# 384 dense token columns in place of 448 in an expert layer, with 192 tokens served by row gathers

## What was changed

64 of the dense tokens become gathered ones. For them 128 slots are folded to 64: each token is put on two partitions (`h_ext`, 64 tokens twice), which take one half of its 128 slots each, so the gathers go from 128 to 192 in each half, and the results of the two partitions are summed by a matmul with a doubled identity in the last stage. The dense width `ND` goes from 448 to 384. The merge stage turns the 64 tokens and stores them (`ext_dram`); the first-search results, so far loaded whole, are loaded tile by tile into two buffers; the second search of the new tile is the fifth, with its indices and gates put on the two partition halves by small DMAs (`fold_extra`).

```diff
-ND = 448
-NSP = T - ND
+ND = 384
+NX = T - P - ND
+GX = P // NX
 NTB = ND // TB
-COLS = (ND, 0, P, 2 * P, 3 * P)
+COLS = (T - P, 0, P, 2 * P, ND)
...
-FIRST, DOUBLE, DOTS = 14, (48, 64), 6
+FIRST, DOUBLE = 20, (48, 64)
+DOTS, EARLY, LATE = 7, 15, 124
...
-FIRST_PARTS = (0, 5, 12, 24, 36)
+FIRST_PARTS = (0, 6, 20, 36, 64)
-TURNED = (12, 24, 36, 48)
+TURNED = (18, 32, 48)
+FOLD = 76
+NDOT = P + NX
...
+def dots_by(s):
+
+    first = EARLY - DOTS + 1
+    if s <= EARLY:
+        return max(s - DOTS + 1, 0)
+    return min(NDOT, first + ((s - EARLY) * (NDOT - first) + LATE - EARLY - 1) // (LATE - EARLY))
+
+
+def adds_of(r):
+
+    n = r * NDOT // P
+    return [(m, m // 3 * 2 + m % 3 if m % 3 < 2 else P + m // 3) for m in range(n, (r + 1) * NDOT // P)]
...
+            def load_tile(i):
+                if i >= 2:
+                    sp.wait_ge(hits_used, i - 1)
+                for part, src in ((val, S["val_dram"]), (idx_f, S["idx_dram"])):
+                    sp.dma_start(part[i % 2], src[:, i * HX * TK:(i + 1) * HX * TK]).then_inc(tile_in[i % 2], 16)
+
+            def fold_extra():
+                sp.wait_ge(ext_ready, 1)
+                for x in range(GX):
+                    part, slots = slice(x * NX, (x + 1) * NX), slice(x * NX, (x + 1) * NX)
+                    sp.dma_start(e_idx[part, P:NDOT], res_flat[1][0:NX, slots].bitcast(U32)).then_inc(ext_folded, 16)
+                    sp.dma_start(e_gate[part, P:NDOT], res_flat[2][0:NX, slots]).then_inc(ext_folded, 16)
...
-                for k in dots_of(s):
-                    token_dot(k)
+                for n in range(dots_by(s - 1), dots_by(s)):
+                    token_dot(n)
...
                 add(r, 0)
-                token_add(r)
+                for m, at_n in adds_of(r):
+                    token_add(m, at_n)
...
             for c in range(KC):
-                mm = pe.transpose(ps_tok[c // 4][:, c % 4, :], tok[:, c * P:(c + 1) * P], ident[:])
+                pe.transpose(ps_tok[c // 4][:, c % 4, :], tok[:, c * P:(c + 1) * P], ident[:])
+                mm = pe.matmul(ps_ext[c // H][:, c % H, :], ext[:, c * P:(c + 1) * P], both[:], start=True, stop=True)
...
+                step(dve.tensor_tensor(extra[:], ps_ext[n // 2][:, 4 * n % H:4 * n % H + 4, :],
+                                       gate[:, c4, 0:1].broadcast_to([P, 4, NX]), ALU.mult))
+                step(dve.tensor_tensor(x[:, c4, ND:T - P], x[:, c4, ND:T - P], extra[:], ALU.add))
```

More of the change, by code:

```diff
@@ L1631, in merge_and_query @@
         h_tok = x[:, 0:4, 0:4 * P]
+        h_ext = h[0:NX, 0:4, 0:4 * P]
         HX = 2 * PH
@@ L1660, in merge_and_query @@
         tok_turned, tok_copied = sem("tok_turned"), sem("tok_copied")
+        ext_turned, ext_copied = sem("ext_turned"), sem("ext_copied")
         ident_clear, ident_ready = sem("ident_m_clear"), sem("ident_m_ready")
@@ L1692, in _ @@
                     load(i + NW + 1, u)
+            sp.wait_ge(ext_copied, 2)
+            sp.dma_start(S["ext_dram"].rearrange("p (a n) -> p a n", a=4), h_ext).then_inc(x_out, 16)
             sp.wait_ge(found, HX)
@@ L1697, in _ @@
             sp.dma_start(S["tok_dram"].rearrange("p (a n) -> p a n", a=4), h_tok).then_inc(x_out, 16)
-            sp.wait_ge(x_out, 64)
+            sp.wait_ge(x_out, 80)
         @block.scalar
@@ L1744, in _ @@
                 act.activation(h_hi[:, c, :], h[:, c, :], ACT.Copy).then_inc(h_hi_done, 1)
+            act.wait_ge(tok_turned, 1)
+            act.wait_ge(ext_turned, 2)
+            act.wait_ge(h_lo_done, 4)
+            for part, turned in enumerate((ps_out[1], ps_s)):
+                act.activation(h_ext[:, 2 * part:2 * part + 2, :], turned[0:NX], ACT.Copy).then_inc(ext_copied, 1)
             def copy_out(i):
@@ L1798, in turn_tokens, with turn_extra @@
                 for c in range(H):
-                    mm = pe.transpose(ps_norm[:, c // 4, (c % 4) * P:(c % 4 + 1) * P], h[:, part * H + c, ND:T], ident[:])
+                    mm = pe.transpose(ps_norm[:, c // 4, (c % 4) * P:(c % 4 + 1) * P], h[:, part * H + c, T - P:T], ident[:])
                 mm.then_inc(tok_turned, 1)
+            def turn_extra(part, out):
+                for c in range(H):
+                    mm = pe.transpose(out[0:NX, c // 4, (c % 4) * P:(c % 4 + 1) * P], h[:, part * H + c, ND:ND + NX],
+                                      ident[:])
+                mm.then_inc(ext_turned, 1)
             pe.wait_ge(std_done, 3)
@@ L1806, in _ @@
             turn_tokens(0)
+            turn_extra(0, ps_out[1])
+            turn_extra(1, ps_s)
             def scores(i, u, first):
@@ L1822, in queries @@
                     pe.wait_ge(out_read[u], i + NW)
+                    if first and u == 1:
+                        pe.wait_ge(ext_copied, 2)
                     for k in range(KC):
@@ L2012, in experts @@
         raw = [sb(f"raw{n}", [P, D]) for n in range(2)]
-        hi = [sb("part_hi", [P, KC, P], F32R)[:], h_hi[:, :, ND:T]]
-        lo = [sb("part_lo", [P, KC, P], F32R)[:], h_lo[:, :, ND:T]]
+        h_ext = S["h_ext"]
+        hi = [sb("part_hi", [P, KC, P], F32R)[:], h_hi[:, :, ND:ND + P]]
+        lo = [sb("part_lo", [P, KC, P], F32R)[:], h_lo[:, :, ND:ND + P]]
         wt = [sb(f"wt{n}", [P, ND]) for n in range(2)]
@@ L2018, in experts @@
         rows = [sb(f"exp_row{n}", [P, D]) for n in range(NG)]
-        tok_a, tok_w = sb("tok_a", [P, P]), sb("tok_w", [P, P])
-        sel = sb("sel", [P, 3, (NTT - 1) * P])
+        tok_a, tok_w = sb("tok_a", [P, NDOT]), sb("tok_w", [P, NDOT])
+        sel, half_sel = sb("sel", [P, 3, ND]), sb("half_sel", [P, 2, P])
         number, tot = sb("number_sel", [P, TK]), sb("tot_sel", [P, PH])
@@ L2036, in experts @@
         cand = of_at(PH * TK * TK)
-        val = of_at(NTT * HX * TK)
+        val = [of_at(HX * TK) for n in range(2)]
         top, diff = heads(of_at(PK)), heads(of_at(PK))
@@ L2041, in experts @@
         hit = [x.rearrange("p (h a b) -> p h a b", h=PH, a=TK) for x in hit]
-        idx_f = of_gates(NTT * HX * TK)
+        idx_f = [of_gates(HX * TK) for n in range(2)]
         count = of_gates(P)
@@ L2046, in experts @@
         colm = [of_acc(Q * P).rearrange("p (j t) -> p j t", j=Q) for n in range(2)]
[L2047 to L2053, removed]
+        pos_flat, half_flat = of_at(PK), [half_sel[:, n, :] for n in range(2)]
+        pos, half = heads(pos_flat.bitcast(U32)), [heads(x.bitcast(U32)) for x in half_flat]
+        half_f = [heads(of_at(PK)), heads(pos_flat)]
+        res_flat = [of_gates(PK) for n in range(3)]
+        res = [heads(x) for x in res_flat]
+        ident = tok_w[:, 0:P]
+        val_of = lambda i: val[i % 2].rearrange("p (x t) -> p x t", x=HX)
+        idx_of = lambda i: idx_f[i % 2].rearrange("p (x t) -> p x t", x=HX)
         ps_u = [ps(f"ps_u{n}", [P, 512]) for n in range(2)]
@@ L2067, in experts @@
         tok_in, tok_gelu, tok_gated = sem("tok_in"), sem("tok_gelu"), sem("tok_gated")
-        tops_in, e_ready = sem("tops_in"), sem("e_ready")
+        tops_in, tile_in, e_ready = sem("tops_in"), [sem(f"tile_in{n}") for n in range(2)], sem("e_ready")
+        ext_ready, ext_folded = sem("ext_ready"), sem("ext_folded")
         top_done, e_done, hits_found, hits_done, hits_used, res_part = (
@@ L2108, in load_gates @@
                     sp.wait_ge(g_out[x], 16 * NTB // 2)
+                sp.wait_ge(ext_folded, 32 * GX)
                 sp.dma_start(gates[:].rearrange("p b j t -> p (b j t)"),
                              S["gates_dram"][g].rearrange("p b n -> p (b n)")).then_inc(gates_in, 16)
-            sp.dma_start(val, S["val_dram"]).then_inc(tops_in, 16)
-            sp.dma_start(idx_f, S["idx_dram"]).then_inc(tops_in, 16)
+            def load_tile(i):
[9 more added lines that the diff above has]
+                    sp.dma_start(e_gate[part, P:NDOT], res_flat[2][0:NX, slots]).then_inc(ext_folded, 16)
+            load_tile(0)
             load(0)
             load(1)
+            load_tile(1)
             sp.dma_start(number[:], I["number"]).then_inc(tops_in, 16)
@@ L2118, in _ @@
             sp.dma_start(h_tok[:], S["tok_dram"]).then_inc(tok_in, 16)
+            for x in range(GX):
+                sp.dma_start(h_ext[x * NX:(x + 1) * NX, :], S["ext_dram"]).then_inc(tok_in, 16)
             for s in range(NK):
                 load(s + 2)
+                for i in range(2, NTT):
+                    if s == FIRST_PARTS[i - 2] + NPART + 2:
+                        load_tile(i)
+                if s == FOLD:
+                    fold_extra()
                 if s:
@@ L2125, in _ @@
                         store_gates(k)
-                if s == DOUBLE[1]:
+                if s == FOLD + 1:
                     load_a(0)
@@ L2142, in _ @@
         def _(pool):
+            adds = [at_n for r in range(NK) for m, at_n in adds_of(r)]
             def gather(n):
@@ L2145, in gather @@
                     pool.wait_ge(row_used, n - NG + 1)
-                table = I["peer_u"] if n < P else I["peer_v"]
```

(76 more changed lines are left out.)

10 lines of the change are left out of this document (2 added, 8 removed).

## The program it belongs to

```python
def peer_ffn(h, w_q, subkeys, exp_u, exp_v):        # h: 576 tokens x 2048
    q = (tb @ w_q).reshape(PEER_BLOCK, 8, 2, 128)
    s = jnp.einsum('thxd,hxnd->thxn', q, subkeys)   # 8 heads, 2 halves, 128 keys
    sv, si = lax.top_k(s, 16)                       # first search
    cand_s = sv[:, :, 0, :, None] + sv[:, :, 1, None, :]
    cand_i = si[:, :, 0, :, None] * 128 + si[:, :, 1, None, :]
    top_s, top_j = lax.top_k(cand_s, 16)            # second search
    e = jnp.take_along_axis(cand_i, top_j, axis=-1) # 8 x 16 experts a token
    g = jax.nn.softmax(top_s, axis=-1)
    a = jax.nn.gelu(jnp.einsum('thkd,td->thk', exp_u[e], tb))
    return jnp.einsum('thk,thkd->td', g * a, exp_v[e])
```

## Where the time went without the edit

| quantity | value |
|---|---|
| time, median of 3 runs (lowest to highest) | 4586.01 us (4562.85 to 4587.26) |
| the profiled execution's own time | 4559.46 us |
| its span | 4557.7 us |
| TensorE matmul busy | 4022.9 us, 88% |
| VectorE busy | 2567.3 us, 56% |
| ScalarE busy | 1280.5 us, 28% |
| GpSimd busy | 586.4 us, 13% |
| weighted add of a gathered row on VectorE (L2435) | 127 of 2343 ns |
| DMA moved | 904.11 MB, 198 GB/s over the span |

### One profiled run, no edit

One profiled execution on the slowest core, in us unless ns is written; L12 is line 12 of the kernel. 1 busy time (PEld: TensorE's weight loads), 2 busy tenths in 40 slices (PEclk: granted clock), 3 DMA queues, 4 the chain that ended last, 5 costly groups with the idle time before them and its releaser, 6 DMA issues. The chain is left out here.

```text
span 4557.7 us, 59146 instructions
## 1 busy us (share of the span) xinstructions
PE 4022.9 (88%) x23138; PEld 3635.4 (80%) x23138; DVE 2567.3 (56%) x4201; ACT 1280.5 (28%) x1487; POOL 586.4 (13%) x526
## 2 busy tenths in 40 slices
PE   5699996635178989799999999999999999999997
PEld 2588884435158979789999999999899999999996
DVE  1311125275814266688886655555576767676765
ACT  1311113112222142224445534442222222222221
POOL 0000000055000000022222211112100000000000
PEclk9899997867589989899999999999999999999998
DMA  8466521322132222366767776678677676767764
GB/s 338 168 239 243 199 79 58 135 37 52 52 129 79 74 107 74 113 234 236 244 239 238 271 251 244 238 246 318 239 253 277 244 285 245 281 248 277 252 245 156
DMA packets 241527, 904.11 MB, mean 198 GB/s; under 512 B 23746, under 2 KB 130626, under 8 KB 155154
## 3 DMA queue, kind: packets, MB, share of 16 engines
q1 hardware_dynamic: 190258, 567.06, 35.1%
q0 software_dynamic: 46592, 335.63, 20.3%
q10 hardware_dynamic: 4576, 0.20, 0.1%
HBM read 814.17 MB, written 84.46 MB: 197 GB/s over the span
## 5 line engine op out<-in xcount | busy, mean ns | idle before, releaser
L2360 DVE TENSOR_TENSOR part_lo<-raw,part_hi 128x2048 fp32r<-128x2048 f32 x128 | 293.4, 2292 | 344.4 <-ACT part_hi L2201 344.2
L2201 ACT ACTIVATE part_hi<-raw 128x2048 fp32r<-128x2048 f32 x128 | 245.2, 1915 | 858.3 <-PE ps_v L2320 338.6
L2201 ACT ACTIVATE h_hi<-raw 128x2048 fp32r<-128x2048 f32 x128 | 245.2, 1915 | 753.8 <-PE ps_v L2320 427.7
L2360 DVE TENSOR_TENSOR h_lo<-raw,h_hi 128x2048 fp32r<-128x2048 f32 x128 | 293.3, 2292 | 250.2 <-ACT h_hi L2201 248.4
L2280 PE MATMUL ps_u<-h_hi,part_hi 128*128 128x448 f32 x1024 | 380.3, 371 | 33.3 <-DVE part_lo L2360 33.3
L2320 PE MATMUL ps_v<-h_hi,part_hi 128*128 128x448 f32 x1024 | 375.9, 367 | 6.6 <-DVE part_lo L2360 4.7
L2280 PE MATMUL ps_u<-h_hi 128*128 128x448 f32 x1024 | 378.0, 369 | 0.0
L2280 PE MATMUL ps_u<-h_lo,part_hi 128*128 128x448 f32 x1024 | 375.9, 367 | 0.0
L2280 PE MATMUL ps_u<-h_hi,part_lo 128*128 128x448 f32 x1024 | 375.6, 367 | 0.0
L2320 PE MATMUL ps_v<-h_lo,part_hi 128*128 128x448 f32 x1024 | 375.6, 367 | 0.0
L2320 PE MATMUL ps_v<-h_hi,part_lo 128*128 128x448 f32 x1024 | 375.5, 367 | 0.0
(11 more groups left out here) (397 smaller groups left out, 8191.0 us busy)
## 6 DMA issues: line engine op xcount, KB each, us to landing
raw<-in_uT SPq DMA_DIRECT2D x128, 1024.0 KB
raw<-in_vT SPq DMA_DIRECT2D x128, 1024.0 KB
qkvu<-in_w_ada POOLq DMA_DIRECT2D x64, 1024.0 KB, 7.0
qkvu<-in_w_ada SPq DMA_DIRECT2D x16, 2048.0 KB, 15.6
w_raw<-in_w_in SPq DMA_DIRECT2D x32, 1024.0 KB
wo_raw<-in_w_out_q SPq DMA_DIRECT2D x32, 1024.0 KB, 4.8
a_scratch<-wt SPq DMA_DIRECT2D x128, 224.0 KB, 2.2
gates_scratch<-acc SPq DMA_DIRECT2D x28, 1024.0 KB, 6.0
```

The source lines that it names most:

```text
L2201: act.activation(hi[n % 2], raw[n % 2][:].rearrange("p (k c) -> p k c", k=KC), ACT.Copy).then_inc(hi_done, 1)
L2360: dve.tensor_tensor(lo[n % 2], raw[n % 2][:].rearrange("p (k c) -> p k c", k=KC), hi[n % 2].bitcast(F32), ALU.subtract).then_inc(lo_done, 1)
```

## Expected

TensorE bounded the expert stage before; after, TensorE, VectorE and DMA end nearly together. 256 items at 9.1 us make 2330 us against 2545, 215 less; about 14 us come back, giving 4385 us, 8 times in 10 between 4285 and 4485.

## Timing with the edit

Faster: a run takes 4.8% less time than it did.

The kernel after took 4364.11 us (median of 4 runs, 4351.17 to 4367.88) against 4586.64 us before (4562.85 to 4587.48): a ratio of 0.952, 95% interval 0.949 to 0.956.

The account below looks back on a forecast made before the run.

Parts of the forecast that it names:

- the forecast's own sums: Expert stage: narrower matmuls take 313 us off, fewer gate groups about 8 more, yet only 215 us less is expected.
- the column term: Expert matmuls on TensorE: 384 columns take 177 ns instead of 202.5, 8.5 us an item, 313 us off alone.
- the rest would follow: Expert stage: VectorE at 7.9 and DMA at 8.4 us an item nearly match TensorE's 8.5; about 9.1 results.
- VectorE's order and nearly full DMA engines: Expert stage: in-order VectorE lets late rows delay splits TensorE needs, so about 9.1 us an item, not 8.5.
- the way to the other side: Expert stage rival: late loads and gathers stall VectorE, 9.9 us an item, kernel ends at 4630 us; slower: 0.07.
- base of 2545 us: Both expert-stage halves before the change: 2545 us, against 2330 us forecast for 256 items at 9.1 us.
- the added steps: Extra merge-stage turns and eight more VectorE steps in the last stage give back about 14 us.

## Looking back

### Why the prediction was right

**The time.** 4364.11 us were measured where 4385 had been forecast, with 4285 to 4485 as range. The kernel got faster because a matmul over 384 columns starts every 173.3 ns and one over 448 every 202.5 ns. With 448 columns put back on TensorE and all else left as in the kernel after, it took 4597.36 us, 14 more than the kernel before beside it. That the forecast lies within 21 us is in part luck: the columns brought 46 us more than forecast, and by the forecast's own sums 106 us of the gain were to be given back in the two halves, where 178 were.

**The size of the column term.** The forecast had 177 ns and 313 us; it measured 173.3 ns and 359 us. It drew a line through a stretch of 288 columns whose mean of 142 ns held slower matmuls too, at a granted clock of 0.94 (in an unbroken run of them one starts every 133.4 ns), and so set the cost of a column too low (0.4 ns; 29.2 ns over 64 columns is 0.46).

**That the rest would follow, but not at full pace.** The forecast had VectorE and the DMA engines follow at 9.1 us an item instead of the 8.5 of the matmuls. Right in size: an item takes 9.12 us in the second half (1167/128), and the matmuls alone are 8.32. VectorE's load of 7.6 us an item there and DMA's of 8.0 are near the forecast's 7.9 and 8.4. That the 9.1 itself came out is luck, since the second half lost its time to something else. In the first half it is 9.83 with the gate products, more than forecast; but that half had also cost more before than the forecast's sum had it, so the saving came out at 188 us of trace for the two halves, against 215.

**The reason given for it, VectorE's order and nearly full DMA engines.** The forecast said that VectorE works in order, so that a late row would hold up the split (the low part of a block) that TensorE needs next. VectorE's order was right in part for the first half and wrong for the second, and it was not late rows in either. In the first, TensorE's listed waits from 1900 to 3090 us come to 75 us, against 5 before: 41 for VectorE's low parts and 33 for ScalarE's steps of the gate matrices. ScalarE itself waited 305 us of the half for GpSimd's part of these (133 before). With a third of VectorE's row work cut to an eighth, the waits came to 37 us (27 and 9) and the half fell from 1258 to 1213 us; with the rows of that third fetched for 16 of 128 partitions instead, they came to 66 and the half to 1247. So VectorE's row work is the larger share, in part by way of GpSimd and ScalarE. TensorE loses time where second searches and the quicker dots fall together. Two windows of 50 us of the kernel after show it, with one of the waits in the first:

```profile
2600.00:2650.00 50.00, 39.83 (x224) 38.84 (x223) 46.61 (x63) 19.01 (x21) 21.22 (x12) 0.90 0.74 266
...
2950.00:3000.00 50.00, 50.00 (x290) 50.00 (x289) 35.94 (x27) 13.77 (x12) 17.90 (x10) 1.00 0.98 385
```

```profile
PE ps_gate L2352 <- ACT acc L2286: 6.2, 1, 6.2
```

In the first VectorE is 93% busy, DMA is at 0.74, and TensorE waits some 10 us: 6.2 for ScalarE's gate step, behind a GpSimd step that had waited 12.3 us for VectorE's second search, and 4.0 for VectorE's low parts. In the second DMA is at 0.98, and TensorE has no gap. There full DMA engines did not stop TensorE; a busy VectorE did in the first. About 32 us that this half gave back more than before (86, of which both cuts at once brought 54) are in neither cut. With both cuts 33 us of TensorE's waits stayed in that stretch, 26 of them for low parts, nearly all while second searches ran; no run took the searches away, so their share is read from the trace and not shown.

**The second half.** Its loss of 102 us (10 before) was not due to the amount of row work: with a third of the dots' and adds' length and of the fetched rows cut at once, it took 1167 us, as without. It came from the ends of the groups of eight items. There the loads of activations and gates, 3 MB, went ahead of the next expert block on one queue. The block came late, ScalarE waited for it up to 17.0 us, and TensorE 1.9 to 6.3. ScalarE's waits for a block from 3300 to 4200 us, before and after (us in total, times, longest):

```profile
ACT part_hi L2201 <- DMA raw<-in_vT: 115.2, 11, 12.3
```

```profile
ACT part_hi L2254 <- DMA raw<-in_vT: 191.8, 13, 17.0
```

With 202.5 ns a matmul these waits had fitted in the slack of the two buffers: TensorE shows no wait in these 900 us before, and with 448 columns put back, all gathers and loads kept, none there for a block. The Trainium skill says in "DMA: Bandwidth & Descriptors", section "Two DMAs through the same engine are not ordered", that descriptors within one queue of one DMA engine start in order; the trace agrees, with loads issued at 3510.5 and 3511.0 us that landed 8.9 and 14.3 us later, and a block issued at 3512.0 that ScalarE could start on only at 3530.3. The second stop was the return of TensorE's loop, whose code was fetched anew each time. Without the two loads the half took 1113 us, with the loop written out 1160, with both edits 1074, against 1065 for the matmuls alone: the two stops overlap, so that taking one away showed half or next to none of the loss. Leaving the loads out also takes 14 times 3 MB off the DMA engines; with all loads kept but each put behind a block of its own the half took 1128 us. That order together with the written-out loop was not run.

**Late rows, the way to the other side.** The forecast's rival had VectorE stall on rows, an item take 9.9 us and the kernel end at 4630 us. The rows did not come late: VectorE waited 17.6 us for them in the whole first half, and in the second no wait for a row is listed. By the forecast's own base of 2545 us for the two halves, 9.9 us an item and the added steps would have given about 4590 us and not 4630.

**The added steps at the two ends.** 14 us had been allowed for the extra turns of the merge stage and the extra VectorE steps of the last one. What follows the last expert matmul took 52 us as before, so the VectorE steps did not add to the path. The expert stage began 4 us sooner; it began at 1888 to 1898 us in runs whose code up to there is that of the kernel after, so a few us for the turns can be neither seen nor ruled out. 14 us in all was too much.

### What to carry to other kernels

When the engine that sets the pace gets faster, look at what comes once in a while and not only at the means: here a burst of 3 MB per eight items had been hidden by 1.4 us more an item, while DMA engines at an even share of 0.98 did not stop TensorE in the window shown. Put such a burst behind the load that is needed next, in pieces: that alone, with all work kept and one of the two loads behind each of two blocks, brought 4364 to 4331 us. Where two stops fall together, an experiment that removes one can show nothing; remove both before calling either harmless.

### What was not expected of the hardware

**Code of a loop.** TensorE's loop of 16 items had its code fetched at each return in the kernel after (55 packets of the instruction queue in 900 us, two waits of together some 4 us each round) and not in the kernel before (7 packets, no such wait), though its body has the same matmuls, only wider. With 448 columns put back it was fetched too (49 packets, 10 waits of 22.0 us), so the width is not the reason. 214 further instructions ahead of the loop, chosen so that its end falls on the instruction number it had before, brought the packets to 3. With the loop written out 37 packets were fetched and no such wait is listed: fetching code did not stop TensorE by itself. What it is about the place was not tried.

**GpSimd beside VectorE.** A gather's issue took GpSimd 938 ns in the second half before and 1943 after. From 3500 to 4100 us its mean was 1936 ns; with VectorE's further adds cut to an eighth it was 1124 there, with the further rows cut instead 1907. So it is VectorE's work and not the rows' bytes. The timeline of the kernel after:

```profile
3506.50 0.94 POOL L2203 DMA_INDIRECT exp_row<-in_peer_v,e_idx  x1 [5.32 <-DVE h_tok L2494]
3513.41 3.00 POOL L2203 DMA_INDIRECT exp_row<-in_peer_v,e_idx  x1 [5.97 <-DVE h_tok L2494]
3516.71 2.36 POOL L2203 DMA_INDIRECT exp_row<-in_peer_v,e_idx  x1 [0.30 <-issue]
...
3513.24 2.35 DVE L2494 SCALAR_TENSOR_TENSOR h_ext<-exp_row,tok_w,h_ext 128x2048 f32<-128x2048 f32 x1
...
3515.98 2.28 DVE L2411 TENSOR_TENSOR h_lo<-raw,h_hi 128x2048 fp32r<-128x2048 f32 x1
```

An issue that begins just behind the start of a second add ends 0.8 us after the add does, and the next one, begun during a split, ends 0.8 us after the split. An add and a split read two tiles in SBUF, and an issue takes its row numbers from a tile there. The Trainium skill states in "SBUF — State Buffer", section "Who interferes with whom", that a VectorE instruction with two inputs in SBUF contends with a GpSimd instruction that reads SBUF. The trace agrees, with 3.00 in place of 0.94 us.
